# Three edits at the entry of a mixture-of-experts loop: a later start on GpSimd, a turned row of work on TensorE, and another order of loads

## The chip, the cores and the metric

The kernel runs on one core of one Trainium2 chip. The metric is the device time of one execution in microseconds (us). TensorE is called PE here, VectorE DVE, ScalarE ACT, GpSimd POOL, and SyncE SP. Each engine works through its own instructions in order and waits on semaphores that others raise. Times inside an execution are counted from the start of the profiled span.

## What is computed

One layer of a decoder trunk is run for 256 prompt tokens and 8 times 8 sample tokens, 320 in all, with 1024 columns each. An attention, a retention and a gated branch share one input projection, and what they give is projected back and added to the tokens. Then comes a mixture of experts:

```python
logits = (x @ router_w).astype(jnp.float32) + router_b.astype(jnp.float32)
top_v, top_i = lax.top_k(logits, TOP_K)          # 4 of 32 experts for each token
gates = jax.nn.softmax(top_v, axis=-1)
...
hdn = xblk @ w1[e] + b1[e]                       # 1024 -> 2048
g, up = hdn[:, :D_FF], hdn[:, D_FF:]
act = (up + 1.0) * (g * jax.nn.sigmoid(g * SWIGLU_ALPHA))
return act @ w2[e] + b2[e]                       # 1024 -> 1024
```

Every one of the 32 experts has 12 MB of float32 weights, so some 400 MB of weights pass from HBM through the core in the second part of the kernel.

## The kernel before

Each engine's program is written out by hand in one function, `build`, as one block for each engine. Nothing schedules it: the order of the lines in a block is the order on the engine.

The experts run one after another in a loop over blocks of 64 token slots. An expert with more than 64 tokens takes two blocks. There are 34 blocks here: two experts take two, and a small table that DVE works out at run time puts these two at about a third and two thirds of the way. The weights of one expert are six units of 2 MB: units 0 and 1, then 2 and 3 give the hidden rows, units 4 and 5 the output. A ring of eight slots in `memory` holds units. SP loads a unit into its slot as soon as PE has used the unit that was there: PE raises `unit_used` after each unit, and SP waits for it (L511, L512). Eight units, those of the first expert and the first two of the second, are loaded ahead of the loop. The last of them (slot 7, L485) goes in two halves of 1 MB, since its second half lies where `T` still holds the normalised tokens.

The entry to the loop, which the change edits, is this chain:

- DVE works out the blocks of each expert and the order of the experts in some 25 small operations on 128 partitions (L1427 to L1454). The last of them, L1451 to L1454, write `table_rows` and raise `diag_ready`.
- PE spreads `table_rows` over the partitions with one matmul (L2028, into PSUM, "table"). Then PE turns the first gathered rows (`turn(1)`, four transposes, L1560), and ACT copies these out (L938).
- DVE runs a scan and `pick_slots` (L1455, L1414), and then copies the table out of PSUM: `slot_base` (L1461), three pieces of `table_i` (L1462 to L1464) and twice the number of blocks (L1466, L1467). The last raises `table_ready`. A subtraction on `slot_rows` follows (L1470), which frees a PSUM bank that PE waits for.
- PE reads three entries of `table_i` into registers (the number of blocks, L2037, and where the first expert begins and ends, L2089 and L2090), enters its loops and starts the first unit's matmuls (L2052).
- SP reads two entries and starts to fill the ring (L499, L502, L512).

Beside it runs the split of the tokens into three bfloat16 parts, for the gathers of all later blocks. POOL subtracts the high parts from `T` (L700, three operations, "h_rest"), ACT rounds what is left (L905, L907, "h_mid"), POOL subtracts again (L708, three operations, which raise `h_split` 1, 2 and 3). POOL's first three wait for `h_high` and for `gathered`, the end of the first gather on PE. SP waits for `h_split` 1 before it loads the gate rows of the sample tokens (eight small loads, L450), and for `h_split` 3 before it loads the last half of slot 7.

SP's part there, before:

```python
sp.wait_ge(h_split, 1)
load_rows(gate2[2][0:64], 10, gate2_in)
sp.wait_ge(h_split, 3)
load_half(1)
sp.wait_ge(table_ready, 1)
```

## Time and profile before

| what | value |
|---|---|
| median of 3 runs | 1496.12 us (1495.77 to 1498.29) |
| the profiled execution | 1500.92 us, of which its span is 1498.8 us |
| PE busy | 1440.3 us, 96% of the span |
| DVE, ACT, POOL busy | 43%, 25%, 9% of the span |
| DMA | 495.78 MB, 331 GB/s on the mean over the span |
| the loop over experts | about 560 to 1490 us of the span |

The profiled execution is 4.8 us longer than the median of the runs without a profile. A difference worked out inside the profile is carried over to the median as it is. A wait for several semaphores is put down to the one that came last. Idle time of an engine that nobody waits for costs nothing.

### The profile page before, as it was taken

The page shows a single profiled execution, that of the slowest core. Times are in us where ns is not written, and L with a number is a line of the kernel's source. Part 1 is how long each engine was busy: PE and PEld are TensorE (multiplying, and loading weights), DVE is VectorE, ACT ScalarE, POOL GpSimd, SP SyncE. Part 2 cuts the span into 40 slices and gives each one's busy share as a digit, 9 for nine tenths or more (in the row PEclk, how much of TensorE's full clock was granted, in tenths as well). Part 3 has the DMA queues.
Part 4 walks back from the last instruction along what each step waited for, and adds up shares of the span by engine and source line. Part 5 has one row for each costly group of instructions (what it writes and reads, how often), then busy time and mean ns, then how long its engine had stood idle before and what let it go on. Part 6 is the DMA issues. An engine that isn't in the chain of part 4 may idle for free.

```text
span 1498.8 us, 21628 instructions
## 1 busy us (share of the span) xinstructions
PE 1440.3 (96%) x8358; PEld 611.8 (41%) x8359; DVE 639.7 (43%) x1052; ACT 374.4 (25%) x618; POOL 135.5 (9%) x127
## 2 busy tenths in 40 slices
PE   5999999999999969999999999999999999999998
PEld 3455565555554543333333333333333333333332
DVE  1241223664268484443443433434435334344354
ACT  2133332312242243121221221221212212212121
POOL 0000000315149420000000000000000000000000
PEclk9999999999999969999999999999999999999999
DMA  9873533353243959999999989999999999999995
GB/s 376 303 290 115 197 122 132 104 182 127 73 153 118 340 231 379 429 427 428 429 429 428 428 374 429 427 428 429 430 427 428 429 385 428 429 427 429 429 429 233
DMA packets 40957, 495.78 MB, mean 331 GB/s; under 512 B 5492, under 2 KB 6292, under 8 KB 11988
## 3 DMA queue, kind: packets, MB, share of 16 engines
q1 hardware_dynamic: 36052, 480.21, 77.5%
q0 software_dynamic: 4864, 14.98, 3.6%
q8 instruction: 30, 0.49, 0.1%
q14 instruction: 11, 0.09, 0.0%
HBM read 490.44 MB, written 4.73 MB: 330 GB/s over the span
## 4 chain that ended last, share of the span: by engine, by line
PE 87%; DMA 6%; DVE 4%; ACT 1%; issue 1%; SPq 0%; POOL 0%; DVEq 0%; POOLq 0%; ACTq 0%
PE ps L2052 29%; PE ps L1598 17%; PE ps L2079 15%; PE ps L1601 5%; DMA memory<-in_w_moe 5%; PE ps L1978 4%; PE ps L1560 4%; PE ps L1994 3%; PE ps L1576 2%; DMA memory<-in_w_dense 1%; PE ps L1999 1%; PE ps L2059 1%; DMA arena<-in_cache_v 1%; PE ps L1710 1%; PE ps L1737 1%
## 5 line engine op out<-in xcount | busy, mean ns | idle before, releaser
L2052 PE MATMUL ps<-memory,arena 128*64 128x512 f32 x2176 | 483.8, 597 | 9.7 <-DMA memory<-in_w_moe 5.8
L1598 PE MATMUL ps<-memory,xT 128*128 128x512 f32 x672 | 297.3, 597 | 1.8 <-ACT xT L785 1.5
L2052 PEld LDWEIGHTS ps<-memory,arena 128*64 128x64 f32 x2176 | 153.4, 137 | 309.3 <-issue 292.5
L2079 PE MATMUL ps<-memory,arena 128*64 128x512 f32 x1088 | 248.5, 598 | 0.1
L1598 PEld LDWEIGHTS ps<-memory,xT 128*128 128x128 f32 x672 | 124.7, 190 | 150.3 <-issue 146.9
L2079 PEld LDWEIGHTS ps<-memory,arena 128*64 128x64 f32 x1088 | 72.4, 136 | 138.2 <-issue 127.5
L1515 DVE TENSOR_SCALAR arena<-ps 128x512 f32<-128x512 f32 x34 | 23.5, 691 | 243.4 <-PE ps L2059 243.4
L934 ACT ACTIVATE xT<-ps 128x512 f32<-128x512 f32 x35 | 20.9, 599 | 317.1 <-PE ps L1978 313.4
L1523 DVE SCALAR_TENSOR_TENSOR xT<-ps,arena,mod 128x1024 f32<-128x1024 f32 x68 | 87.0, 1279 | 8.7 <-PE ps L1994 8.7
L1526 DVE TENSOR_TENSOR R<-R,xT 128x1024 f32<-128x1024 f32 x68 | 83.3, 1225 | 2.4
L1601 PE MATMUL ps<-memory,xT 128*64 128x256 f32 x672 | 80.9, 396 | 0.0
L1513 DVE TENSOR_SCALAR arena<-ps 128x512 f32<-128x512 f32 x34 | 23.5, 691 | 109.1 <-PE ps L2059 109.1
L1978 PE MATMUL ps<-W,arena 128*64 128x512 bf16 (+1 forms) x408 | 65.9, 387 | 0.0
L1601 PEld LDWEIGHTS ps<-memory,xT 128*64 128x64 f32 x672 | 48.1, 142 | 31.6 <-issue 9.8
L938 ACT ACTIVATE arena<-ps 128x512 f32<-128x512 f32 x35 | 20.9, 597 | 156.9 <-PE ps L1560 156.9
L966 ACT ACTIVATE arena<-arena 128x512 f32<-128x512 f32 x34 | 21.4, 629 | 150.2 <-DVE arena L1513 150.2
L1529 DVE SCALAR_TENSOR_TENSOR xT<-ps,arena,memory 128x512 f32<-128x512 f32 x34 | 25.5, 750 | 71.9 <-PE ps L1999 71.9
L1994 PE MATMUL ps<-xT,arena 64*128 64x512 bf16 x408 | 55.9, 380 | 0.0
L1503 DVE TENSOR_TENSOR xT<-ps,xT 128x512 f32<-128x512 f32 x34 | 23.5, 691 | 63.4 <-ACT xT L962 63.4
L761 ACT ACTIVATE memory<-ps 128x512 f32<-128x512 f32 (+1 forms) x52 | 24.9, 484 | 77.4 <-PE ps L1598 57.8
L962 ACT ACT_TABLE_LOAD x34 | 43.6, 1283 | 0.9 <-issue 0.3
L966 ACT ACT_TABLE_LOAD x34 | 43.6, 1283 | 0.6
(338 smaller groups left out, 1245.5 us busy)
## 6 DMA issues: line engine op xcount, KB each, us to landing
memory<-in_w_moe SPq DMA_DIRECT2D x191, 2048.0 KB, 20.7
memory<-in_w_dense SPq DMA_DIRECT2D x33, 2048.0 KB, 9.3
memory<-in_state POOLq DMA_DIRECT2D x8, 256.0 KB, 6.8
out_sample_retention<-memory POOLq DMA_DIRECT2D x8, 256.0 KB, 5.2
memory<-mod_rows SPq DMA_DIRECT2D x4, 512.0 KB, 8.7
memory<-in_w_moe SPq DMA_DIRECT2D x2, 1024.0 KB, 11.3
arena<-in_b POOLq DMA_DIRECT2D x9, 128.0 KB, 3.6
R<-in_x_prompt SPq DMA_DIRECT2D x1, 1024.0 KB, 10.2
```

The source lines that it names most:

```text
L962: A(y_parts[:, 0, :], ps[:, 2, :], ACT.Copy).then_inc(y_high, 1)
L966: A(g_act, g_cut, ACT.Gelu_apprx_sigmoid).then_inc(g_act_ready, 1)
L1523: X.scalar_tensor_tensor(out=halves(grown), in0=ps[:, 6:8, :], scalar=gate_last[:, t:t + 1], in1=halves(gate2[t]), op0=ALU.mult, op1=ALU.m ...
L1526: X.tensor_tensor(R[:, t, :], R[:, t, :], grown, ALU.add).then_inc(summed, 1)
L1560: return nc.tensor.transpose(out, in_, ident[0:r, 0:r], **kw)
L1576: last = mm(aux_bank(name)[32 * j:32 * j + 32, 0:128], silu_c[:, k, :], wv[:, k, 128 * j:128 * j + 128], start=(k == 0), stop=(k == KD - 1 ...
L1598: last = mm(banks[t][0], xT[:, k, t * P:t * P + P], wv[:, k, :], start=(k == 0), stop=(k == KD - 1), skip_group_check=True)
L1601: last = mm(banks[2 + a][0], xT[:, k, 2 * P:TOKENS], wv[:, k, 256 * a:256 * a + 256], start=(k == 0), stop=(k == KD - 1), skip_group_check ...
L1978: last = mm(ps[64 * a:64 * a + 64, 3, :], pick[0:rows, t, :], part[0:rows, HALF * a:HALF * a + HALF], start=(t == 0 and m == 0), stop=(t = ...
L1994: last = mm(ps[:, first + a, :], pickT[64 * a:64 * a + 64, t * P:(t + 1) * P], y_parts[64 * a:64 * a + 64, n, :], start=(n == 0), stop=(n ...
L2052: last = mm(ps[64 * a:64 * a + 64, half, :], xgT[:, k, j % 2, :], wv[:, k, HALF * a:HALF * a + HALF], start=(j % 2 == 0 and k == 0), stop= ...
L2079: last = mm(ps[64 * a:64 * a + 64, 2, :], actT[:, k, j - 4, :], wv[:, k, HALF * a:HALF * a + HALF], start=False, stop=(j == 5 and k == 3), ...
```

## The change

Four things are edited, and one small thing with them.

- POOL's three "h_rest" operations wait for `diag_ready` too, that is for the table rows on DVE.
- PE's `turn(1)` stands ahead of the table matmul. Since ACT now copies the turned rows to `xgT` before the matmul has read `table_rows`, `table_rows` moves to another place of the arena.
- DVE copies the four rows of the table out of PSUM in one operation of 256 elements, the number of blocks in one more of a single element, which raises `table_ready`, and `slot_base` comes behind these. The number of blocks is copied once and not twice.
- SP waits for `table_ready` ahead of the second half of slot 7, and loads this half after the ring's first unit. For that the first of the ring's loops over four experts is written out (`load_group(0)`).
- PE reads the number of blocks behind the loop over the experts and not ahead of it.

```diff
-ORDER_AT = MAX_BLOCKS + 2 + NEXP
+ORDER_AT, FIRST_AT = 2 * MAX_BLOCKS, 3 * MAX_BLOCKS
+TOTAL_AT = FIRST_AT + NEXP
...
-    table_rows = cut(1536, 4, MAX_BLOCKS)
+    table_rows = cut(5056, 4, MAX_BLOCKS)
...
-        sp.wait_ge(h_split, 3)
-        load_half(1)
         sp.wait_ge(table_ready, 1)
...
-        with sp.Fori(0, NEXP // 4 - 1) as g:
+        def load_group(g):
...
                 sp.wait_ge(unit_used, EXPERT_UNITS * blocks + u % EXPERT_UNITS)
                 sp.dma_start(ring[:, u % SLOTS, :], ...).then_inc(unit_in[u % SLOTS], 16)
+                if isinstance(g, int) and u == 0:
+                    sp.wait_ge(h_split, 3)
+                    load_half(1)
+
+        load_group(0)
+        with sp.Fori(1, NEXP // 4 - 1) as g:
+            load_group(g)
...
             pool.wait_ge(h_high, 3)
             pool.wait_ge(gathered, 1)
+            pool.wait_ge(diag_ready, 1)
...
-        done(X.tensor_scalar(slot_base, table[:, 1, :], float(BLOCK), None, ALU.mult))
-        done(X.tensor_copy(table_i[0:1, 0:MAX_BLOCKS], table[0:1, 0, :]))
-        done(X.tensor_copy(table_i[0:1, ORDER_AT:ORDER_AT + NEXP], table[0:1, 2, 0:NEXP]))
-        X.tensor_copy(table_i[0:1, MAX_BLOCKS + 1:MAX_BLOCKS + 1 + NEXP], table[0:1, 3, 0:NEXP]).then_inc(used("table"), 1)
+        done(X.tensor_copy(table_i[0:1, :], aux_bank("table")[0:1, 0:4 * MAX_BLOCKS]))
+        done(X.tensor_copy(table_i[0:1, TOTAL_AT:TOTAL_AT + 1], cum_of[0:1, NEXP - 1:NEXP]), table_ready)
+        X.tensor_scalar(slot_base, table[:, 1, :], float(BLOCK), None, ALU.mult).then_inc(used("table"), 1)
         aux_taken(dve, "table")
-        done(X.tensor_copy(table_i[0:1, MAX_BLOCKS:MAX_BLOCKS + 1], cum_of[0:1, NEXP - 1:NEXP]))
-        done(X.tensor_copy(table_i[0:1, MAX_BLOCKS + 1 + NEXP:ORDER_AT], cum_of[0:1, NEXP - 1:NEXP]), table_ready)
...
         last.then_inc(aux_ready, 1)
+        turn(1)
         pe.wait_ge(diag_ready, 1)
         aux_free("table")
         mm(aux_bank("table")[:, 0:4 * MAX_BLOCKS], ones[0:NEXP, :], table_rows[0:NEXP].rearrange("p a g -> p (a g)"),
            start=True, stop=True).then_inc(aux_ready, 1)
-        turn(1)
...
-        n_blocks = pe.value_load(table_i[0:1, MAX_BLOCKS:MAX_BLOCKS + 1], min_val=NEXP, max_val=MAX_BLOCKS - 1)
...
                 with pe.Fori(before + 1, through + 1) as i:
                     expert_block(i, g, c)
+        n_blocks = pe.value_load(table_i[0:1, TOTAL_AT:TOTAL_AT + 1], min_val=NEXP, max_val=MAX_BLOCKS - 1)
```

The order on three engines shows what moved. Names are the program's tensors; "waits" lists semaphores that the instruction, or one of the bare waits ahead of it, waits for; `ISA` rows are register work. First PE at the end of the entry, before:

```order
L2023 MATMUL ps<-consts,arena 32x64 x2
L2028 MATMUL ps<-arena,consts 128x256 [waits aux_used0,diag_ready]
L1560 MATMUL ps<-consts,xT 128x128 [waits xg_rows]
L1560 MATMUL ps<-consts,xT 128x128 x3
L2037 TENSOR_LOAD table_i [waits b1_split,aux_used0,y_clean,aux_used2,aux_used1,table_ready]
```

The same place after the change:

```order
L2028 MATMUL ps<-consts,arena 32x64 x2
L1565 MATMUL ps<-consts,xT 128x128 [waits xg_rows]
L1565 MATMUL ps<-consts,xT 128x128 x3
L2034 MATMUL ps<-arena,consts 128x256 [waits aux_used0,diag_ready]
L2091 UNCONDITIONAL_BRANCH [waits b1_split,aux_used0,y_clean,aux_used2,aux_used1,table_ready]
```

The four transposes stand ahead of the table matmul, and a read of `table_i` is gone. Next DVE, from the last table row to the subtraction on `slot_rows`, before:

```order
L1454 SCALAR_TENSOR_TENSOR arena<-consts,arena 128x64 [waits dve_step]
L1455 SCALAR_TENSOR_TENSOR arena<-consts,arena 128x32 [waits diag_ready]
L1414 TENSOR_TENSOR arena<-consts,arena 128x192 [waits dve_step]
L1461 TENSOR_SCALAR arena<-ps 128x64 [waits aux_ready]
L1462 CAST table_i<-ps 1x64 [waits dve_step]
L1463 CAST table_i<-ps 1x32 [waits dve_step]
L1464 CAST table_i<-ps 1x32 [waits dve_step]
L1466 CAST table_i<-arena 1x1 [waits aux_used0]
L1467 CAST table_i<-arena 1x1 [waits dve_step]
L1470 TENSOR_TENSOR arena<-ps,arena 32x320 [waits slots_turned,table_ready]
```

The same place after the change:

```order
L1462 SCALAR_TENSOR_TENSOR arena<-consts,arena 128x64 [waits dve_step]
L1463 SCALAR_TENSOR_TENSOR arena<-consts,arena 128x32 [waits diag_ready]
L1422 TENSOR_TENSOR arena<-consts,arena 128x192 [waits dve_step]
L1469 CAST table_i<-ps 1x256 [waits aux_ready]
L1470 CAST table_i<-arena 1x1 [waits dve_step]
L1471 TENSOR_SCALAR arena<-ps 128x64 [waits table_ready]
L1475 TENSOR_TENSOR arena<-ps,arena 32x320 [waits slots_turned,aux_used0]
```

Six operations out of the table have become three, and the one-element CAST from the arena still ends the table. Last SP, from the gate rows to the ring's first unit, before:

```order
L450 DMA memory<-mod_rows 8x1024 [waits h_split]
L450 DMA memory<-mod_rows 8x1024 x7
L485 DMA memory<-in_w_moe 128x2048 [waits h_split]
L504 UNCONDITIONAL_BRANCH [waits table_ready]
L504 ISA
L499 TENSOR_LOAD table_i
L499 ISA x2
L502 ISA
L502 TENSOR_LOAD table_i
L502 ISA x2
L511 REGISTER_ALU
L512 ISA [waits unit_used]
```

The same place after the change:

```order
L451 DMA memory<-mod_rows 8x1024 [waits h_split]
L451 DMA memory<-mod_rows 8x1024 x7
L498 TENSOR_LOAD table_i [waits table_ready]
L498 ISA x2
L501 TENSOR_LOAD table_i
L501 ISA x2
L511 REGISTER_ALU
L512 ISA [waits unit_used]
L512 DMA memory<-in_w_moe 128x4096
L486 DMA memory<-in_w_moe 128x2048 [waits h_split]
```

The half of slot 7 (128x2048) has gone from ahead of the table's reads to behind the ring's first unit (128x4096).

## Rows read from the trace of the kernel before

**Rows 1.** The chain that ended last: start us, us, what.

```profile
545.88 2.11 DVE arena L1448
548.01 2.09 DVE arena L1449
550.12 2.03 DVE arena L1450
552.18 0.32 DVE arena L1451
...
553.51 1.23 PE ps L2028 x2
...
559.66 9.91 PE ps L2052 x32
...
589.75 6.87 PE ps L2052 x32
...
616.79 6.87 PE ps L2052 x32
...
840.56 34.91 DMA memory<-in_w_moe
```

**Rows 2.** Stretches: busy us of each engine (x instructions), PEclk, DMA share, GB/s.

```profile
559.60:566.20 6.60, 6.54 (x18) 2.05 (x20) 3.43 (x1) 2.41 (x6) 5.25 (x3) 0.56 0.25 60
567.00:892.00 325.00, 321.15 (x1794) 111.29 (x1792) 135.36 (x216) 74.87 (x98) 0.00 (x0) 1.00 1.01 428
892.00:897.00 5.00, 5.00 (x26) 1.72 (x24) 2.12 (x6) 2.44 (x3) 0.00 (x0) 1.00 0.28 85
833.30:891.90 58.60, 54.77 (x306) 18.62 (x302) 22.58 (x36) 12.40 (x16) 0.00 (x0) 1.00 1.00 428
```

**Rows 3.** Timeline of POOL at the entry: start us, us, what, [idle before <-releaser].

```profile
545.75 6.32 POOL L700 TENSOR_TENSOR memory<-memory,W 64x1024 f32<-64x1024 f32 x3 [3.73 <-PE ps L1966]
558.57 2.12 POOL L708 TENSOR_TENSOR W<-memory,W 64x1024 bf16<-64x1024 f32 x1 [6.50 <-ACT W L907]
560.65 2.12 POOL L708 TENSOR_TENSOR mod<-memory,W 128x1024 bf16<-128x1024 f32 x1
562.73 2.12 POOL L708 TENSOR_TENSOR low<-memory,W 128x1024 bf16<-128x1024 f32 x1
```

**Rows 4.** Timeline of SP's loads at the entry.

```profile
560.71 2.65 SPq L450 DMA_DIRECT2D memory<-mod_rows  x8
564.88 0.36 SPq L485 DMA_DIRECT2D memory<-in_w_moe  x1
567.23 0.38 SPq L512 DMA_DIRECT2D memory<-in_w_moe  x1
```

**Rows 5.** Timeline of DVE at the entry.

```profile
553.75 0.36 DVE L1414 TENSOR_TENSOR arena<-consts,arena 128x192 bf16<-128x192 f32 x1
...
555.02 0.21 DVE L1462 CAST table_i<-ps 1x64 int32<-1x64 f32 x1
...
555.87 0.14 DVE L1467 CAST table_i<-arena 1x1 int32<-1x1 f32 x1
556.05 0.48 DVE L1470 TENSOR_TENSOR arena<-ps,arena 32x320 bf16<-32x320 f32 x1
...
561.44 3.43 DVE L1480 COPY arena<-arena 128x3 f32<-128x3 f32 x1 [2.36 <-ACT arena L953]
```

**Rows 6.** Timeline of DVE and POOL in two earlier stretches, 418 and 454 us.

```profile
418.28 5.36 DVE L1218 TENSOR_SCALAR stat<-stat 128x8 f32<-128x8 f32 x1
...
418.00 3.75 POOL L640 TENSOR_TENSOR memory<-memory,consts 64x1024 f32<-64x1024 f32 x2
421.71 1.89 POOL L607 TENSOR_TENSOR memory<-memory,consts 128x1024 f32<-128x1024 f32 x1
...
454.14 0.69 DVE L1273 TENSOR_TENSOR memory<-ps,memory 128x512 f32<-128x512 f32 x1
...
452.99 3.48 POOL L590 TENSOR_TENSOR memory<-memory,arena 128x512 f32<-128x512 f32 x2
```

More of the change, by code:

```diff
@@ L177, in build @@
     arena = sb("arena", [P, ARENA])
-    table_i = sb("table_i", [1, ORDER_AT + NEXP], I32)
+    table_i = sb("table_i", [1, 4 * MAX_BLOCKS], I32)
     top_i = sb("top_i", [P, 3, 8], U32)
@@ L493, in _ @@
         load_rows(gate2[2][0:64], 10, gate2_in)
-        sp.wait_ge(h_split, 3)
-        load_half(1)
         sp.wait_ge(table_ready, 1)
         def blocks_before(e):
-            return sp.value_load(table_i[0:1, bass.ds(MAX_BLOCKS + 1 + e, 1)], min_val=1, max_val=MAX_BLOCKS)
+            return sp.value_load(table_i[0:1, bass.ds(FIRST_AT + e, 1)], min_val=1, max_val=MAX_BLOCKS)
         def expert_at(place):
             return sp.value_load(table_i[0:1, bass.ds(ORDER_AT + place, 1)], min_val=0, max_val=NEXP - 1)
-        with sp.Fori(0, NEXP // 4 - 1) as g:
+        def load_group(g):
             for u in range(4 * EXPERT_UNITS):
@@ L957, in _ @@
         act.wait_ge(table_ready, 1)
-        n_blocks = act.value_load(table_i[0:1, MAX_BLOCKS:MAX_BLOCKS + 1], min_val=NEXP, max_val=MAX_BLOCKS - 1)
+        n_blocks = act.value_load(table_i[0:1, TOTAL_AT:TOTAL_AT + 1], min_val=NEXP, max_val=MAX_BLOCKS - 1)
         act.wait_ge(y_clean, 1)
@@ L1492, in _ @@
         dve.wait_ge(table_ready, 1)
-        n_blocks = dve.value_load(table_i[0:1, MAX_BLOCKS:MAX_BLOCKS + 1], min_val=NEXP, max_val=MAX_BLOCKS - 1)
+        n_blocks = dve.value_load(table_i[0:1, TOTAL_AT:TOTAL_AT + 1], min_val=NEXP, max_val=MAX_BLOCKS - 1)
         dve.wait_ge(sample_spread, 2)
@@ L2088, in _ @@
             for c in range(4):
-                before = pe.value_load(table_i[0:1, bass.ds(4 * g + (MAX_BLOCKS + 1 + c), 1)], min_val=0, max_val=MAX_BLOCKS - 1)
-                through = pe.value_load(table_i[0:1, bass.ds(4 * g + (MAX_BLOCKS + 2 + c), 1)], min_val=1, max_val=MAX_BLOCKS - 1)
+                before = pe.value_load(table_i[0:1, bass.ds(4 * g + (FIRST_AT + c), 1)], min_val=0, max_val=MAX_BLOCKS - 1)
+                through = pe.value_load(table_i[0:1, bass.ds(4 * g + (FIRST_AT + 1 + c), 1)], min_val=1, max_val=MAX_BLOCKS - 1)
                 with pe.Fori(before + 1, through + 1) as i:
                     expert_block(i, g, c)
+        n_blocks = pe.value_load(table_i[0:1, TOTAL_AT:TOTAL_AT + 1], min_val=NEXP, max_val=MAX_BLOCKS - 1)
         pe.wait_ge(pick_widened, 1)
```

## The prediction, made before the changed kernel ran

> **What bounds the kernel now.** I read the chain that ended last first, then the stretches, then each engine's timeline at the entry. The reader should see two different limits, one behind the other.
>
> At the entry, 545 to 560 us, the chain is a single thread [rows 1]: DVE's table, the table matmul, six copies, the subtraction, 3.1 us of PE's register work (from the subtraction's end at 556.53, [rows 5]), the first expert's matmuls at 559.66. Three of DVE's operations there take 2.11, 2.09 and 2.03 us, while the next one, of the same width, takes 0.32. They coincide with three POOL operations that take 6.32 us together, 545.75 to 552.07 [rows 3]. Each of the three ends just after one of POOL's ends: POOL holds them up.
>
> From 567 us on the limit is another one. For 325 us the DMA engines are busy with a share of 1.01, without a gap [rows 2]. PE needs 27.04 us for a block (589.75 to 616.79, [rows 1]). 2 MB of weights, 2.097 million bytes, take 4.9 us at 428 GB/s, so a single-block expert takes PE 27 us and DMA 29.4. The loads fall behind by 2.4 us an expert until the eight slots are eaten up: at 840.56 the chain turns into DMA for 34.91 us [rows 1], and in the two blocks' time from 833.3 to 891.9 PE is idle for 58.60 - 54.77 = 3.8 us [rows 2]. Behind the first expert with two blocks the ring is full: DMA falls to a share of 0.28 in 892 to 897 [rows 2]. From there both engines are tied to the moment at which PE came out of that wait. **So the end of the kernel moves by as much as the unbroken stream of loads begins earlier, and not by as much as PE begins earlier,** as long as the wait at 870 us remains. It remains if PE gains more than DMA does.
>
> The stream begins now with the half of slot 7, issued at 564.88, and the ring's first unit at 567.23 [rows 4]. All bytes are the same in the changed kernel, so I look for the time at which its stream begins: there it is the ring's first unit, with the half right behind it (3 MB, 7.3 us of DMA work, enough until PE has used the next unit).
>
> **The change part by part.**
>
> *POOL held until the table rows stand.* The three held operations cost 6.23 us; at the 0.32 of the next one [rows 1] they would cost 1.0 at most, and the first is of one element only, so I take 0.8. `diag_ready` comes 5.4 us earlier: before, the table matmul starts on it at 553.51 [rows 1], then at about 548.1. I call this time D. POOL starts its six operations just after D, 548.2.
>
> *What POOL now hits.* The scan comes out ahead of POOL. `pick_slots` (0.36 us, two inputs in the arena, [rows 5]) is of the kind that was held, and waits for POOL's first operation (2.1 us). It ends at about D + 2.6. Before, the table matmul ended at 554.74 [rows 1], 1.3 us after `diag_ready`, and the copies out of it began then, so 1.3 us are given back. The wide copy reads PSUM. A DVE operation with one input in PSUM took its 0.69 us at 454.14 in the middle of POOL's work from 452.99 to 456.47 [rows 6], so I take it as free of the hold. Its length is an estimate from 0.21 us for 64 elements [rows 5] and one element a nanosecond: 0.4.
>
> *Six copies into three.* Before, from the start of the first copy to the end of the subtraction: 554.74 to 556.53, 1.8 us [rows 1, 5]. Then: 0.4 + 0.14 + 0.2 + 0.48 and small gaps, 1.4. That gains 0.4.
>
> *One table read less on PE.* Two reads and the loop's set-up take SP 1.99 us, from the end of the half's issue at 565.24 to 567.23 [rows 4], so one costs at most 1.0; PE's 3.1 us hold three and the set-up of two loops, and 0.6 is the floor I take. I use 0.8. The read behind the loop lies beside PE's last matmuls; if it did not, it would give the 0.8 back.
>
> *The turning ahead of the table.* Its four transposes need `xg_rows`, which the first gather releases like POOL's start at 545.75 [rows 3], so they lie in PE's idle time ahead of D, and ACT's rounding, which started behind it in the entry, is free to follow POOL. No gain on PE's path. But it moves POOL: before, POOL idled 6.50 us for ACT ahead of its second three [rows 3]. Then the six follow one another: 548.2 + 3 x 2.1 + 2.1 for the fourth, and about 0.1 for DVE in between, so `h_split` 1 rises at 556.7, where it rose at 560.69 [rows 3].
>
> *PE's start:* 559.66 - 5.4 + 1.3 - 0.4 - 0.8 = 554.4, that is 5.3 us earlier than before [rows 1]. How soon is the first unit used? Before, 18 matmuls of 32 had started by 566.2, at a mean clock of 0.56 [rows 2]; a unit has 16, so it was used some 6.5 us after the start. PE was idle before and comes up at the lower of its two clock levels. In later blocks 32 matmuls take 6.87 us [rows 1], so a unit takes 3.4 at the full level and 6.9 at the lower. When the level rises is not tied to the start, so I take 5.1 to 6.9, 6.0 in the middle: 560.4.
>
> *SP:* gate rows at 556.7, eight issues of 2.65 us, then the two table reads. These take 1.99 us less the first loop's set-up, 1.8: the first unit can go out at 561.2. The half no longer stands ahead, and `h_split` 3, two POOL operations after the fourth with DVE's larger operations in between, comes at about 561.2 too.
>
> So the first ring unit goes out at 561.2 to 561.3, set by SP; PE's 560.4 has come before. The stream began with an issue at 564.88. **Sum: -3.6 us,** 1500.92 - 3.6 = 1497.3 for the profiled execution. Carried over to the median of the runs before: **1492.5 us**. PE gains 5.3 us at its start, so some 1.7 us more of waiting appear at 870 us. The later place of the half costs nothing: its slot is needed in the second block, 27 us on.
>
> Bounds of the sum: with PE's unit at 6.9 us instead of 6.0 the first load goes at 561.5 (-3.4); if POOL is held up by 0.5 us more in each of the first four, 563.2 (-1.7); if SP's reads cost 1.0 less, 560.5, since PE then decides (-4.4).
>
> **The rivals.**
>
> *The one-element copy is held for one POOL operation.* The last step to `table_ready` copies one element from arena to `table_i`, both in SBUF. Before, it ran in 0.14 us [rows 5] with POOL idle, so no row shows this shape against POOL. Copies of 3 elements and scalar operations of 8 were held (3.43 us at 561.44, [rows 5]; 5.36 us at 418.28, [rows 6]). If it is held until POOL's second operation ends, at D + 4.6 and not D + 3.2, PE starts at 555.9, uses its unit at 561.0 to 562.8, and the stream begins at about 562: -2.9, so 1493.2.
>
> *It slips between POOL's second and third operation and waits for the third.* `table_ready` at D + 6.7, PE at 557.9, the unit used at 564.0: about -0.8, so 1495.3, within the measurement.
>
> *It waits for all of POOL's six.* This is the one on the other side. The two rows just named did not get in between two POOL operations: at 418.28 the operation ended behind the third in a row [rows 6], at 561.44 behind the second [rows 3, 5]. Against it: at 548.01 an operation of one SBUF tensor got in behind one [rows 1], with the next waiting. The six now run in a row to D + 13.1 = 561.2. Then 0.8 us for `slot_base` and the subtraction, 2.3 for PE, 6.0 to 6.9 for the first unit: 570.5 to 571, against 564.88. That is 5.6 to 6 us slower, 1501.9. It decides from the point where the unit is used after 564.9, which is `table_ready` after D + 7.2: a copy held beyond POOL's third operation loses. In the Trainium skill, "VectorE: DVE Perf Modes", section "Mode 2×_2P", a copy from SBUF to SBUF runs through both ports when the outermost count is even or the same on both sides, and "SBUF — State Buffer", section "Who interferes with whom", has such an operation and GpSimd's lock each other out for a whole instruction. By that rule the one-element copy would be held, once or to the end; the trace before agrees for 3 and 8 elements, and no row shows one element.
>
> *The stream of loads doesn't bind.* Then PE's whole 5.3 us reach the end: 1490.8. The share of 1.01 and the wait at 840 us speak against it.
>
> **How the numbers follow.** Chances: the sum as it stands 0.45; held once 0.25; held for two, or `pick_slots` held longer, 0.12; held beyond the third, 0.13; the full gain of PE 0.05. Measurements of this kernel can tell about 0.2%, 3.0 us, from no change. Of the first case 0.38 lies beyond -3.0 (its centre is -3.6, its spread about 0.6), of the second 0.09, of the last 0.04: faster 0.51. The case held beyond the third splits into 0.12 slower and 0.01 within: slower 0.12. Same: 0.37. The range leaves out 0.12 above and some below: 1491.5, near the bound of -4.4, to 1497.2, where the third case and the scatter of the runs end. The likeliest case alone lies between 1491.7 and 1493.4.
>
> **What would show it.** DVE's three long rows shrink to 0.3 us or less. `pick_slots` grows to about 2.4 us. The one-element CAST takes 0.14 us (the sum), about 1.5 (held once), or more. L2052's first row starts at 554.4 (555.9 if held once). POOL's six operations lie in a row from 548 to 561. SP issues the ring's first unit near 561.2, with the half behind it. PE's idle time near 870 us grows from 3.8 to about 5.5 us. The prediction is wrong if the loads stop for lack of a free slot between 562 and 870 us, if ACT's rounding delays POOL, or if the unit is used later than 563 us because the clock rises late.

## The result, and the profile after

| | before | after |
|---|---|---|
| median of 20 runs each, us | 1496.62 | 1501.22 |
| ratio after to before, 95% interval | | 1.0023 [1.0012, 1.0034] |
| span of the profiled execution, us | 1498.8 | 1501.2 |

By the ratio the changed kernel is 0.23% slower, some 3.4 us (the medians differ by 4.6). The prediction was 1492.5 with a range up to 1497.2; the time lies above it, on the side that had a chance of 0.12. Here is the chain that ended last, of the changed kernel, at the entry and at PE's late wait (start us, us, what):

```profile
548.08 10.53 DVE arena L1422
558.61 0.34 DVE table_i L1469
...
559.90 2.47 issue
562.37 8.51 PE ps L2056 x32
...
842.53 35.07 DMA memory<-in_w_moe
```

and the timelines of DVE, POOL and SP (SyncE) there:

```profile
547.50 0.28 DVE L1462 SCALAR_TENSOR_TENSOR arena<-consts,arena 128x64 f32<-128x64 f32 x1
...
548.08 10.53 DVE L1422 TENSOR_TENSOR arena<-consts,arena 128x192 bf16<-128x192 f32 x1
558.53 0.40 DVE L1469 CAST table_i<-ps 1x256 int32<-1x256 f32 x1
558.97 0.14 DVE L1470 CAST table_i<-arena 1x1 int32<-1x1 f32 x1
...
559.41 0.48 DVE L1475 TENSOR_TENSOR arena<-ps,arena 32x320 bf16<-32x320 f32 x1
```

```profile
540.47 1.38 POOL L722 MEMSET xT<- 128x1536 bf16 x1 [34.57 <-DVE arena L1430]
547.96 6.28 POOL L708 TENSOR_TENSOR memory<-memory,W 64x1024 f32<-64x1024 f32 x3 [6.11 <-DVE arena L1462]
554.20 2.12 POOL L716 TENSOR_TENSOR W<-memory,W 64x1024 bf16<-64x1024 f32 x1
556.28 2.12 POOL L716 TENSOR_TENSOR mod<-memory,W 128x1024 bf16<-128x1024 f32 x1
558.36 2.23 POOL L716 TENSOR_TENSOR low<-memory,W 128x1024 bf16<-128x1024 f32 x1
```

```profile
556.35 2.65 SPq L451 DMA_DIRECT2D memory<-mod_rows  x8
567.65 0.39 SPq L512 DMA_DIRECT2D memory<-in_w_moe  x1
568.10 0.42 SPq L486 DMA_DIRECT2D memory<-in_w_moe  x1
```

The table rows stand at 547.8, the end of L1462 (before, the last held operation alone ended at 552.15, [rows 1]). Then `pick_slots` (L1422) takes 10.53 us instead of 0.36 [rows 5]. It comes up during POOL's first operation and gets in only ahead of the sixth, which starts at 558.36 and is 0.11 us longer for it. Behind it the copy from PSUM takes 0.40 and the one-element copy 0.14 us, both while POOL's sixth runs. PE starts at 562.37 (before 559.66, [rows 1]); the first ring unit goes out at 567.65, where the half had gone out at 564.88 [rows 4]. From there on it is the picture of before [rows 2]:

```profile
567.60:892.00 324.40, 319.97 (x1788) 110.68 (x1786) 133.16 (x211) 71.94 (x93) 0.00 (x0) 1.00 1.00 426
833.00:897.00 64.00, 60.01 (x330) 20.37 (x328) 25.01 (x42) 14.75 (x20) 0.00 (x0) 1.00 0.98 417
```

The DMA engines are busy with a share of 1.00, and in the stretch around 870 us PE is idle for 64.00 - 60.01 = 4.0 us (3.8 before). The stream of loads began later, and the end came later.

**A zero for the comparisons.** The runs of one kernel scatter by 10 us or more, and the profiled executions show that much of it lies ahead of the entry: POOL's memset (L714 before, L722 after), its last work before the changed place, starts between 534.6 and 542.6 us in the fourteen profiled executions, though nothing ahead of it is edited.

```profile
540.64 1.38 POOL L714 MEMSET xT<- 128x1536 bf16 x1 [34.63 <-DVE arena L1422]
```

So I count from the start of that memset. The columns: start of PE's first expert, start of the unbroken stream of loads, end of the span, and the last less each of the other two. The stream starts with the first ring unit; where the half goes out ahead of it, with the half, or, if a gap lies between, at the ring unit less the half's 2.45 us of work (1.05 MB at 428 GB/s, [rows 2]).

```
run (edit)                           PE start  stream     end   end-PE  end-stream
before                                   19.0    24.2   958.2    939.2       934.0
after                                    21.9    27.2   960.7    938.8       933.5
e1  half ahead again                     21.9    25.0   958.5    936.6       933.6
e2  POOL not held                        23.8    30.4   963.8    940.0       933.4
e3  POOL held until picked               11.9    21.0   954.0    942.0       933.0
e4  pick_slots behind the copies         21.1    26.9   960.0    938.8       933.1
e6  e3, SyncE's first unit ahead         11.7    18.3   955.4    943.6       937.1
e7  before + POOL held                   23.0    26.6   960.0    937.1       933.4
e8  e3, low 2 as POOL's third            12.9    19.4   952.1    939.2       932.7
e9  three operations repeated            24.5    30.3   963.5    939.0       933.3
e10 POOL held once, not three times      13.7    20.5   953.6    940.0       933.1
e11 pick_slots behind all PE waits for   12.3    20.3   953.4    941.1       933.1
e12 before + a wait long met             19.5    24.7   958.0    938.5       933.3
e13 together                             12.0    18.6   951.7    939.7       933.1
```

In thirteen of the fourteen the end comes 932.7 to 934.0 us behind the start of the stream, though that start itself moves over 11.8 us. Behind PE's start, in the same thirteen, it comes after 936.6 to 942.0. The mechanism of the prediction, that the end moves with the stream of loads, holds. The fourteenth, e6, has a gap in its stream (below).

Each line of the table is one execution. The timed runs carry the scatter from ahead of the entry too, and in e3, e10 and e11 the interval of their ratio does not hold the shift that the table shows; it is said there.

### The profile page after: what moved, and what is told of

Its sections match the earlier page's. It is cut to its first block, busy times and chain, and to the rows that moved or that the text cites. A ratio compares the mean times of both kernels' runs of the same rounds, so it can differ in the third digit from the quotient of the medians.

```text
span 1501.2 us, 21614 instructions
## 1 busy us (share of the span) xinstructions
PE 1438.4 (96%) x8358; PEld 610.8 (41%) x8359; DVE 640.5 (43%) x1049; ACT 375.2 (25%) x618; POOL 135.5 (9%) x127
## 4 chain that ended last, share of the span: by engine, by line
PE 85%; DMA 9%; DVE 5%; ACT 1%; issue 1%; SPq 0%; POOL 0%; DVEq 0%; POOLq 0%; ACTq 0%
PE ps L2056 28%; PE ps L1603 17%; PE ps L2083 15%; DMA memory<-in_w_moe 7%; PE ps L1606 5%; PE ps L1983 4%; PE ps L1565 4%; PE ps L1999 3%; PE ps L1581 2%; DMA memory<-in_w_dense 1%; PE ps L2004 1%; PE ps L2063 1%; DMA arena<-in_cache_v 1%; PE ps L1715 1%; PE ps L1742 1%
## 5 line engine op out<-in xcount | busy, mean ns | idle before, releaser
L1581 PE MATMUL ps<-memory 128*32 128x128 f32 x768 | 27.9, 308 | 16.6 <-DMA memory<-in_w_dense 15.2
```

Of the source, the lines that this page charges most:

```text
L1581: last = mm(aux_bank(name)[32 * j:32 * j + 32, 0:128], silu_c[:, k, :], wv[:, k, 128 * j:128 * j + 128], start=(k == 0), stop=(k == KD - 1 ...
```

## The experiments

### Where the loss lies: e1, e3, e4, e11

**e1.** SyncE's order alone undone:

```diff
+        sp.wait_ge(h_split, 3)
+        load_half(1)
         sp.wait_ge(table_ready, 1)
...
-                if isinstance(g, int) and u == 0:
-                    sp.wait_ge(h_split, 3)
-                    load_half(1)
```

> The changed kernel, with one part undone: SyncE again issues the half of the second expert's unit ahead of the table reads and the first ring unit. My theory (the end moves with the begin of the unbroken stream of loads; pick_slots, held through five of GpSimd's operations, put that begin 2.8 us later): DVE's and PE's rows stay as in the changed kernel (pick_slots 10.5 us, first ring unit issued near 567.6), but the half now goes out at about 560.7, when GpSimd's sixth operation ends, and its 1 MB (2.45 us of DMA work at the 428 GB/s of the profile) is gone from the stream behind 567.6. So the end comes about 2.4 us earlier than in the changed kernel, level with the kernel before (0 to +0.5 us against it). Rival, that the end goes by PE's start and not by the loads: no difference from the changed kernel, +3.4 us against before.

Measured: ratio to before 0.9991 [0.9974, 1.0008]; from the memset 958.5, that is +0.3 to before and -2.2 to the changed kernel. SP's loads:

```profile
555.81 0.36 SPq L486 DMA_DIRECT2D memory<-in_w_moe  x1
563.09 0.38 SPq L514 DMA_DIRECT2D memory<-in_w_moe  x1
```

The half goes out 7.3 us ahead of the ring unit, so its 2.45 us of work are done by then. PE starts where it starts in the changed kernel (21.9). So the order of SyncE costs 2.2 us where the table comes late. That it gains where the table comes early isn't shown, as no run has an early table with the half ahead; the traces below speak against it for POOL's old order. In e3 `h_split` 3, for which the half waits, rises at 561.41, and the ring unit goes out at 561.68; in e10 it is 555.86 against 555.82, in e11 555.68 against 555.86. With the half ahead the stream would begin at about the same time, by an estimate from these numbers. Only with POOL's new order (e8: 562.44 against 560.62) is there a gain to be had, an estimate of 1.8 us.

**e3.** POOL's wait moved on by two DVE operations:

```diff
-            pool.wait_ge(diag_ready, 1)
+            pool.wait_ge(picked, 1)
```

> The changed kernel, with GpSimd's wait moved on by two DVE operations: it waits for picked (raised by pick_slots) and no longer for diag_ready. My theory (the whole loss is the hold of pick_slots): pick_slots takes some 0.35 us at about 548.1, GpSimd's six start at about 548.7 and run in a row, the wide CAST of the table comes at about 549.4, table_ready near 550 if the one-element CAST isn't held; the first ring unit is then set by SyncE (h_split 1 at 557.1, eight gate rows 2.65 us, two table reads 1.8 us): 561.5, against 564.88 before, so 3 to 3.5 us faster than before. Rival A, the one-element CAST is held by a GpSimd operation once (its row 1.5 to 2 us, table_ready near 551.5): the same time, since SyncE still comes last; the row alone tells. Rival B, the one-element CAST is held through several operations like pick_slots (table_ready past 556): the first unit is used after 564 and the time is that of before or worse.

Measured: 0.9944 [0.9921, 0.9966], a gain of 5.1 to 11.8 us in the timed runs; from the memset 954.0, 4.2 us earlier than before. What the timed runs gain beyond the 4.2 us no trace shows. DVE, and POOL's first three:

```profile
548.33 0.36 DVE L1422 TENSOR_TENSOR arena<-consts,arena 128x192 bf16<-128x192 f32 x1
...
549.27 0.14 DVE L1470 CAST table_i<-arena 1x1 int32<-1x1 f32 x1
...
550.35 0.17 DVE L1479 TENSOR_REDUCE arena<-arena 128x3 f32<-128x12 f32 x1 [0.16 <-DVE arena L1475]
550.55 0.18 DVE L1480 RECIPROCAL arena<-arena 128x3 f32<-128x3 f32 x1
550.76 8.60 DVE L1481 TENSOR_TENSOR arena<-arena 128x12 f32<-128x12 f32 x1
```

```profile
548.86 6.29 POOL L708 TENSOR_TENSOR memory<-memory,W 64x1024 f32<-64x1024 f32 x3 [6.76 <-DVE arena L1422]
```

`pick_slots` takes its 0.36 us, and table and PE follow at once. The one-element copy at 549.27 takes 0.14 us inside POOL's first operation: it isn't held. Nor are TENSOR_REDUCE (0.17) and RECIPROCAL (0.18). The TENSOR_TENSOR of 12 elements right behind them is, for 8.60 us, again up to POOL's sixth (at 559.29); neither PE's start nor SyncE waits for it. In "SBUF — State Buffer", section "Who interferes with whom", the Trainium skill has operations of two SBUF inputs contend with GpSimd's reads, and reductions never; these rows agree. By the same section the one that issues first gets the shared ports for its whole instruction, and the other blocks; here the DVE operation lost to five instructions in a row, of which four started after it had come up, and the measurement decides.

PE starts 7.1 us earlier than before and the stream 3.3 us earlier, so PE has to wait more later. The stretches of e3 (busy us of each engine):

```profile
580.00:820.00 240.00, 235.98 (x1310) 81.25 (x1307) 96.07 (x158) 52.76 (x69) 0.00 (x0) 1.00 1.01 428
820.00:900.00 80.00, 75.98 (x417) 25.94 (x418) 31.14 (x50) 18.55 (x24) 0.00 (x0) 1.00 0.96 406
```

and of the kernel before:

```profile
580.00:820.00 240.00, 239.98 (x1333) 83.45 (x1333) 99.09 (x159) 55.78 (x72) 0.00 (x0) 1.00 1.01 428
820.00:900.00 80.00, 76.17 (x429) 26.16 (x427) 33.86 (x54) 18.24 (x24) 0.00 (x0) 1.00 0.95 403
```

PE's idle time in 580 to 900 us is 4.0 + 4.0 us in e3 and 0.0 + 3.8 before: 4.2 us more.

**e4.** `pick_slots()` moved from ahead of the copies out of the table to behind `slot_base`; POOL held as in the changed kernel.

```diff
-        pick_slots()
         aux_filled(dve, "table")
...
         aux_taken(dve, "table")
+        pick_slots()
         dve.wait_ge(slots_turned, 1)
```

> The changed kernel, with pick_slots moved in DVE's order from ahead of the table's copies to behind them (behind slot_base). GpSimd still starts at diag_ready, so its six operations run from 548 to 560.6 and the one-element CAST (both sides in SBUF) comes while GpSimd's first one runs. This puts the question of my prediction's rivals by itself: is a one-element copy held? Theory 1, it isn't held (0.14 us as in the changed kernel, where it ran inside GpSimd's sixth): table_ready near 550, PE's first expert near 552.5, first ring unit near 561.2, 3 to 3.7 us faster than before, which is the sum of the prediction. Theory 2, it is held once: its row 1 to 2 us, time the same within 0.5 us. Theory 3, it waits like pick_slots through several operations: table_ready past 556, time as before or slower. In all three pick_slots itself is held again, for up to 10 us, now with the table behind it.

Measured: 1.0006 [0.9989, 1.0022]; from the memset +1.8 to before.

```profile
551.28 0.14 DVE L1468 CAST table_i<-arena 1x1 int32<-1x1 f32 x1
...
551.71 9.01 DVE L1422 TENSOR_TENSOR arena<-consts,arena 128x192 bf16<-128x192 f32 x1
560.75 0.48 DVE L1474 TENSOR_TENSOR arena<-ps,arena 32x320 bf16<-32x320 f32 x1
```

On the copy the first theory is right: 0.14 us at 551.28, with POOL's first operation running since 550.06. On the time it is wrong: I had overlooked that PE's start waits for the subtraction of the slot rows too (L1474 here), which now stood behind `pick_slots` and came at 560.75. **e11** mends that, with `pick_slots()` one place further on:

```diff
         aux_taken(dve, "slots")
         dve.sem_inc(pickT_ready, 1)
+        pick_slots()
```

> The run with pick_slots behind the table's copies, mended: there the subtraction for the slot rows, for which PE waits too, stood behind pick_slots, and PE's start went by it. Here pick_slots stands behind that subtraction as well, so that nothing that PE waits for at its start stands behind it; GpSimd starts at diag_ready. Theory (all of the loss is that something PE waits for stands behind a DVE operation that GpSimd holds): table_ready about 1.5 us behind the table rows, first expert about 12 us behind GpSimd's memset, first ring unit at about 20.3 (set by SyncE: GpSimd's fourth operation, gate rows, table reads), end 3.5 to 4.5 us earlier than before, measured from the memset; pick_slots is again passed over, for 7 to 9 us, which costs nothing. Rival: what stands behind pick_slots now (the gates, for which the first block's rows wait) holds the first block up; then PE stalls inside the first block by several us, and the stream of loads with it.

```profile
545.48 8.22 DVE L1422 TENSOR_TENSOR arena<-consts,arena 128x192 bf16<-128x192 f32 x1 [0.16 <-DVE arena L1473]
```

Measured: from the memset 953.4, 4.8 us earlier than before and 7.3 earlier than the changed kernel, with table_ready 1.7 us behind the table rows. `pick_slots` is passed over for 8.22 us, and the end doesn't come later for it. The timed runs show less: 0.9991 [0.9975, 1.0006], with single runs from 1490.61 to 1498.84, where the kernel before has 1494.76 to 1503.00 beside them. Both ends lie some 4 us lower, and the median 1.9; by the interval alone e11 can't be told from before.

### The hold alone: e2, e7

**e2**, the changed kernel without its hold:

```diff
             pool.wait_ge(gathered, 1)
-            pool.wait_ge(diag_ready, 1)
```

> The changed kernel without GpSimd's wait on diag_ready; the earlier turning, the merged copies and SyncE's order stay. GpSimd's first three operations then lie where they lay before (5.1 us behind its memset's start) and, since the turning is early, the second three follow at once, so all six run in a row over DVE's table. Theory (an operation of two SBUF inputs that comes up while GpSimd's first one runs slips in only ahead of the sixth): either DVE's L1456 is held for 10 us, or, as before, three operations are held for some 2.1 us each and the ones behind them for more; the table rows then stand at the earliest where they stood before (7.7 us behind the last GpSimd operation before them in the best case) and at worst some 4 us later, pick_slots runs free behind GpSimd's sixth, and table_ready comes level with the changed kernel or up to 2 us later. End against the changed kernel: 0 to +2 us; against before +2.5 to +5 us. Rival (the hold on diag_ready is the part that costs, as it puts GpSimd on pick_slots): level with before or better.

Measured: 1.0030 [1.0016, 1.0043]; from the memset +5.6 to before, beyond the +2.5 to +5 expected. DVE (POOL's six start at 547.64, 549.73, 551.88, 553.97, 556.05 and 558.12):

```profile
547.71 2.23 DVE L1457 SCALAR_TENSOR_TENSOR arena<-consts,arena 128x64 f32<-128x64 f32 x1
549.98 2.01 DVE L1458 TENSOR_SCALAR arena<-consts,arena 128x64 f32<-128x64 f32 x1
552.03 6.18 DVE L1459 TENSOR_SCALAR arena<-consts,arena 128x64 f32<-128x64 f32 x1
558.25 2.04 DVE L1460 TENSOR_SCALAR arena<-arena,consts 128x64 f32<-128x64 f32 x1
```

The first two get in ahead of POOL's second and third, the third is passed over at the fourth and fifth and gets in ahead of the sixth, the fourth waits for its end. The rows stand 11.3 us later than in the changed kernel, and the end comes 3.1 us later. So with the turning ahead of the table, taking the hold out makes the profiled execution worse; the timed runs hardly tell the two apart (1.0030 and 1.0023).

**e7**, the kernel before with the hold and nothing else:

```diff
             pool.wait_ge(gathered, 1)
+            pool.wait_ge(diag_ready, 1)
```

> The kernel before, with nothing but GpSimd's wait on diag_ready added (three waits, one line). Theory (pick_slots passed over by GpSimd's queue): the table rows stand 5.6 us earlier, pick_slots is held as long as GpSimd's operations follow one another without a gap. Here the turning lies behind the table matmul, which needs only diag_ready, so ACT's rounding is early enough and all six follow one another; pick_slots takes about 10.5 us, table_ready comes some 4 us later than before. The half leaves SyncE at the end of the sixth operation, about 12.6 us behind the table rows, and covers 2.45 us of the stream, which begins for the rest with the first unit used: +1 to +2 us against before. Rival (the early table rows reach the end): 3 to 5 us faster than before.

```profile
543.25 10.54 DVE L1415 TENSOR_TENSOR arena<-consts,arena 128x192 bf16<-128x192 f32 x1
```

Measured: 1.0004 [0.9990, 1.0019]; from the memset +1.8 to before. `pick_slots` takes 10.54 us there too. The hold by itself brings the long `pick_slots`; the other parts of the change aren't needed for it. What it costs here, 1.8 us, is shown by the profiled execution alone: the timed runs can't be told from before.

### Who gets in between two POOL operations: e9, e10, e12

Before, three operations lost one POOL operation each; now one lost five. **e9** repeats those three ahead of `pick_slots` (they write the same values again):

```diff
+        done(X.tensor_tensor(next_first, first_block, key_n[:, 1:2], ALU.add))
+        done(X.tensor_scalar(begun, iota, first_block, None, ALU.is_ge))
+        done(X.scalar_tensor_tensor(out=held, in0=iota, scalar=next_first, in1=begun, op0=ALU.is_lt, op1=ALU.mult))
         pick_slots()
```

> The changed kernel with three DVE operations repeated ahead of pick_slots: the subject is which DVE operations get in between two GpSimd operations. The three are those that were held in the kernel before, for one GpSimd operation each (2.11, 2.09, 2.03 us; the addition of one element, the TENSOR_SCALAR and the SCALAR_TENSOR_TENSOR of 64 elements); they write the same values again. Theory 'shape' (it is pick_slots' own form, three-dimensional inputs with a repeated one, that lets it be passed over): the three are again held 2.1 us each and end behind GpSimd's first, second and third operation, and pick_slots then waits behind them for the sixth or the end. Theory 'queue' (it is how GpSimd's operations are queued: six that are all released at once leave no gap but the one ahead of the last): the first of the three, one element wide, is itself held some 10.5 us, and the others and pick_slots run behind it in 0.3 us each or wait for the sixth's end (2.2 us).

Measured (a single run): from the memset 963.5.

```profile
548.78 10.33 DVE L1465 TENSOR_TENSOR arena<-arena 128x1 f32<-128x1 f32 x1
559.15 2.08 DVE L1466 TENSOR_SCALAR arena<-consts,arena 128x64 f32<-128x64 f32 x1
561.26 0.28 DVE L1467 SCALAR_TENSOR_TENSOR arena<-consts,arena 128x64 f32<-128x64 f32 x1
```

The one-element addition that took 2.11 us before [rows 1] takes 10.33 now. Size and form of the DVE operation aren't the cause. One thing that differs is what stands ahead of POOL's operations: the added wait stands ahead of each of the first three, though from the second on it is long met. **e10** leaves it ahead of the first alone:

```diff
-            pool.wait_ge(diag_ready, 1)
+            if t == SPLIT_ORDER[0]:
+                pool.wait_ge(diag_ready, 1)
```

> The changed kernel, with GpSimd's wait on diag_ready only ahead of its first operation; the second and third keep their two old waits. Nothing can start earlier by this, since the first one holds the others back. The question is why the one-element addition got in between GpSimd's first and second operation in the kernel before and was passed over four times, for 10.33 us, behind the added wait. Theory A (the added wait ahead of the second and third operation is what keeps DVE out: in the runs so far DVE got in ahead of the second and third only where this wait is missing): pick_slots gets in ahead of the second operation, takes about 2.1 us and ends some 2.4 us behind the table rows, as the prediction had it; table_ready about 3 us behind the rows; the first ring unit is set by SyncE, about 20.3 us behind GpSimd's memset (before: 24.2 for the half), and the end comes 3.5 to 4.5 us earlier than before, measured from the memset. Theory B (the cause lies elsewhere): pick_slots 10.5 us, the ring unit at 27.2, the end 2.5 us later than before.

```profile
542.91 2.31 DVE L1423 TENSOR_TENSOR arena<-consts,arena 128x192 bf16<-128x192 f32 x1
...
545.58 0.14 DVE L1471 CAST table_i<-arena 1x1 int32<-1x1 f32 x1
...
547.27 6.60 DVE L1483 TENSOR_TENSOR arena<-arena 128x384 f32<-128x384 f32 x1
```

`pick_slots` takes 2.31 us: it gets in ahead of the second operation. table_ready comes 3.1 us behind the rows (11.3 in the changed kernel), the first ring unit at 20.5, the end at 953.6 from the memset: 4.6 us earlier than before, 7.1 earlier than the changed kernel. The counter-test is **e12**, the kernel before with a met wait ahead of the same three operations:

```diff
             pool.wait_ge(gathered, 1)
+            pool.wait_ge(first_picked, 1)
```

> The kernel before, with a wait added ahead of each of GpSimd's first three operations that has been met for 5 us (first_picked, on which GpSimd waited for its memset already): no operation can start later by it, only the number of conditions is the one of the changed kernel. Theory A (the added wait keeps DVE out): the three DVE operations that took 2.11, 2.09 and 2.03 us become one of some 6.2 us and two of 0.3, the same sum, so the table rows stand within 0.5 us of where they stood (12.8 us behind the memset) and the time is that of before. Theory B (the cause lies elsewhere): three of 2.0 to 2.1 us, as before.

```profile
544.40 0.16 DVE L1449 TENSOR_TENSOR arena<-arena 128x1 f32<-128x1 f32 x1
544.60 6.20 DVE L1450 TENSOR_SCALAR arena<-consts,arena 128x64 f32<-128x64 f32 x1
550.83 0.28 DVE L1451 SCALAR_TENSOR_TENSOR arena<-consts,arena 128x64 f32<-128x64 f32 x1
```

One operation of 6.20 us (a single run, like e9), and the next one is free: DVE no longer gets in ahead of the second and third. Theory A holds in both directions, in one execution each: one more condition ahead of POOL's second and third operation, though long met, keeps DVE out there. Why is open, and an added wait is also one more line in POOL's program; no run tells the two apart. It isn't the whole rule: ahead of POOL's fourth and fifth no held operation got in, in any run with the old order of the six, and those carry no added condition. In e13 (below) the fourth is an "h_rest" with its two old waits alone, and it too goes ahead of a waiting DVE operation, which is passed over to the end of the sixth:

```profile
546.83 8.09 DVE L1484 TENSOR_TENSOR arena<-arena 128x12 f32<-128x12 f32 x1
```

```profile
548.60 2.11 POOL L710 TENSOR_TENSOR memory<-memory,W 128x1024 f32<-128x1024 f32 x1
```

So the two old waits don't always let DVE in.

The timed runs of e10 don't show its gain: 1.0006 [0.9987, 1.0025], with single runs from 1490.75 to 1505.26. The profiled execution is the shortest of the twelve. Only one execution of each kernel has a trace, so I can't say what the longer runs lose; that `pick_slots` is passed over in some of them is possible and not shown. It stays open, and so the 4.6 us are shown by the profiled execution alone.

### Faster than both: e6, e8, e13

**e6** is e3 with the one-element copy ahead of `pick_slots`, and with SyncE's first unit ahead of the gate rows:

```diff
-        sp.wait_ge(h_split, 1)
-        load_rows(gate2[2][0:64], 10, gate2_in)
...
                 if isinstance(g, int) and u == 0:
+                    sp.wait_ge(h_split, 1)
+                    load_rows(gate2[2][0:64], 10, gate2_in)
                     sp.wait_ge(h_split, 3)
```

> A version meant to be faster than both: GpSimd waits for picked; the one-element copy of the total and pick_slots come ahead of that, the table's copy from PSUM is the last step to table_ready (224 elements wide, so that it leaves the total alone); SyncE issues the first ring unit ahead of the eight gate rows and the half. Theory (the stream of loads sets the end): table_ready near 549.9, first expert near 552.4, its first unit used 5.1 to 6.9 us after, SyncE's table reads long over, first ring unit at 557.5 to 559.3 against 564.88 before: 5.5 to 7.4 us faster than before, near 1490. Rival: the half and the second ring unit come too late behind the gate rows and the stream has a gap of some us behind its first unit; then only as much as the SyncE-bound version gains, 3 to 3.5 us. Rival 2, the wait of PE near 870 us is gone and the loads no longer bind: the gain ends at about that wait's growth, PE's own 7 us.

Measured: 0.9964 [0.9944, 0.9983]; from the memset 2.8 us earlier than before, less than e3. The first unit went out at 18.3, as expected, but the gate rows were now issued behind its 2 MB. The chain, and ACT's wait for them:

```profile
555.86 7.16 DMA memory<-mod_rows
```

```profile
563.05 0.63 ACT L963 ACTIVATE memory<-memory 64x512 f32<-64x512 f32 x1 [6.01 <-DMA memory<-mod_rows]
```

ACT waits 6.01 us for the rows (in e3, with the rows ahead of the unit, it starts on them at 562.85, 2.9 us after their last issue, without a wait for them), PE stalls in its first block (busy 1.65 of the 6 us from 562 on), and no slots come free: a gap of some 3.8 us in the stream (937.1 against 933.3). The rival had the place right, not the mechanism.

**e8** is e3 with another order of POOL's six:

```diff
-        for t in SPLIT_ORDER:
-            h_rest_of(t)
-        for t in SPLIT_ORDER:
-            h_low_of(t)
+        h_rest_of(2)
+        h_rest_of(0)
+        h_low_of(2)
+        h_rest_of(1)
+        h_low_of(0)
+        h_low_of(1)
```

> The version with GpSimd held to picked, and GpSimd's six in another order: rest 2, rest 0, low 2, rest 1, low 0, low 1, so that h_split 1, for which SyncE's gate rows wait, comes after the third operation and not after the fourth. Theory (there SyncE's gate rows and table reads set the start of the stream of loads; the end moves with that start): h_split 1 comes about 6.4 us behind GpSimd's start, not 8.4, the first ring unit 10.9 us behind it, not 12.8, and the end 1.5 to 2 us earlier than in the version with the old order, some 5.5 to 6 us earlier than in the kernel before (measured from GpSimd's memset to the end). Rival 1: PE's first unit is used only 10 to 10.7 us behind GpSimd's start (9.97 in the version with SyncE's order changed), so up to 1 us of it is lost. Rival 2: ScalarE's two roundings for rest 2 (2 x 1.06 us) end later than GpSimd's second operation, GpSimd has a gap, and DVE's held operation slips in there; no change in the end.

Measured: 0.9970 [0.9953, 0.9987]; from the memset 6.1 us earlier than before and 1.9 earlier than e3. The timed runs show the gain over before, but none over e3 (0.9970 against 0.9944). **e13** puts e8, e10 and e11 together and moves SyncE's gate rows behind its two table reads, ahead of the wait for the first unit:

```diff
-        sp.wait_ge(h_split, 1)
-        load_rows(gate2[2][0:64], 10, gate2_in)
...
+                if isinstance(g, int) and u == 0:
+                    sp.wait_ge(h_split, 1)
+                    load_rows(gate2[2][0:64], 10, gate2_in)
                 sp.wait_ge(unit_used, EXPERT_UNITS * blocks + u % EXPERT_UNITS)
```

> A version from what the runs showed: GpSimd waits for diag_ready once, ahead of its first operation only, and computes in the order rest 2, rest 0, low 2, rest 1, low 0, low 1; pick_slots stands behind the subtraction for the slot rows; SyncE reads the table ahead of the eight gate rows. Theory (the end follows the start of the stream of loads; from that start to the end it took 932.7 to 934.0 us in all kernels whose stream had no gap): table_ready 9 us behind GpSimd's memset, PE's first expert at 12.3, its first unit used at 18 to 19; SyncE's table reads end at 11, h_split 1 comes at 14, its gate rows end at 16.7; so now PE sets the start: first ring unit at 18.0 to 19.0, and the end at 951 to 952.5, some 6 to 7 us earlier than in the kernel before (958.2). Rival: h_split 3, for which the half behind the ring's first unit waits, comes at 20.5 with GpSimd's new order, and the two units behind it are late, so that the stream has a gap of 1 to 2 us: 953 to 954.

```profile
553.23 0.39 SPq L513 DMA_DIRECT2D memory<-in_w_moe  x1
554.92 0.37 SPq L486 DMA_DIRECT2D memory<-in_w_moe  x1
```

Measured: 1489.70 us median, 0.9948 [0.9928, 0.9968]; from the memset 951.7, 6.5 us earlier than before and 9.0 earlier than the changed kernel. The first unit goes out at 18.6, now set by PE.

## Why the prediction was wrong

- *What bounds the kernel:* right. The stream started 2.9 us later (24.2 to 27.2), the end came 2.5 us later; the table above shows the same for all kernels but e6.
- *POOL held, D 5.4 us earlier:* right, 12.8 to 7.3 behind the memset, 5.5.
- ***`pick_slots` "waits for POOL's first operation (2.1 us). It ends at about D + 2.6":* this step failed.** It waited for five and ended at D + 10.8. The rows for it were there: an operation that ended behind POOL's third in a row and one that ended behind the second [rows 3, 5, 6]. I used them for the one-element copy, as a rival, and not for the operation that I had just said was held. A part of the cause went unseen too: the diff adds not only a hold, but a third condition ahead of POOL's second and third operation. With that condition gone the step comes out as forecast in e10's trace: 2.31 us, at D + 2.6. Why the fourth and fifth pass DVE over as well stays open.
- *The copies:* right. 0.40, 0.14, 0.23 and 0.48 us, 1.36 from first to last where 1.4 was expected, all beside POOL.
- *One table read less on PE:* 2.47 us of register work instead of 3.12, a gain of 0.65 against 0.8.
- *The turning ahead of the table:* right. POOL's six run in a row and `h_split` 1 rises at 556.3 (556.7 expected).
- *First unit used 5.1 to 6.9 us after PE's start:* 5.3 (562.37 to 567.65), at the early end. PE's start itself came 14.6 us behind D, not 6.3.
- *SyncE at 561.2, 13.1 us behind D, sum -3.6:* not reached by the changed kernel, since `table_ready` came only at 559.1, and with it PE's start. Where `pick_slots` is out of the way, SyncE sets the start as computed: 13.2 us behind D in e10 and 13.0 in e11, the stream 3.7 and 3.9 us earlier than before.
- *The rivals:* the one on the other side gave 1501.9 for a copy held through all six. Its turning point (`table_ready` after D + 7.2) fits: D + 11.3 was measured, and the time is longer. Its price, 5.6 to 6 us, does not: the stream came 2.9 us later. That its 1501.9 lies near the measured 1501.22 is luck. The operation was wrong too: the one-element copy took 0.14 us inside a POOL operation wherever it was seen. For it I had leaned on the Trainium skill, "VectorE: DVE Perf Modes", section "Mode 2×_2P"; read as I read it there, the rule isn't borne out for this one-element CAST.
- *PE's wait near 870 us grows to 5.5 us:* 4.0 here, as PE and the stream were late together. In e3, where PE gains more than the stream, it grows by 4.2 us.

## What to carry to other kernels

When DVE and GpSimd work side by side, ask of each DVE operation with two SBUF inputs how many queued GpSimd operations it can lose to, and put what others wait for ahead of it (e11, e13), or start GpSimd behind it (e3). A wait that is repeated ahead of each GpSimd operation is worth a trial with the repeats gone; here one profiled execution gained by it and the timed runs did not. Where loads set the end, price an edit by when the unbroken stream starts, and compare executions from a fixed event just ahead of the edit.

## What was not expected of the hardware

- A DVE operation can be passed over by five GpSimd operations in a row: 10.53 us for one of 0.36, 10.33 us for a one-element addition.
- Whether it got in ahead of GpSimd's second and third operation went with the conditions ahead of these: 2.31 us with the two old waits there, 10.53 with a third that had long been met; 6.20 instead of about 2 in the kernel before, once a met wait was added. Two old waits ahead of the fourth did not let it in: 8.09 us (e13).
- Beside a running GpSimd operation a one-element CAST from float to integer took its 0.14 us, TENSOR_REDUCE 0.17 and RECIPROCAL 0.18.
- The last of eight small loads issued behind one of 2 MB landed 7.16 us after its issue.
